# Squares of a norm in eight buffers summed together, and its scale and shift on Pool

### What is the reference?

```python
def rms_norm(x, g):
    xf = x.astype(jnp.float32)
    y = xf * lax.rsqrt(jnp.mean(xf * xf, axis=-1, keepdims=True) + EPS)
    return (y * g.astype(jnp.float32)).astype(x.dtype)

def modulate(h, shift, scale):
    return h * (1.0 + scale) + shift

def sq_relu_mlp(h, w1, w2):
    return jnp.square(jax.nn.relu(h @ w1)) @ w2

for l in range(DEPTH):
    hp = modulate(rms_norm(xp, norm_g[l, 0]), mp[0], mp[1])     # the same for xs
    ...                                                          # attention or convolution mixers
    xp = xp + mp[2] * o_p
    hp = modulate(rms_norm(xp, norm_g[l, 1]), mp[3], mp[4])
    xp = xp + mp[5] * sq_relu_mlp(hp, mlp_w1[l], mlp_w2[l])
y_prompt = rms_norm(xp, final_g)
```

### What was edited?

The squares of a norm go to eight buffers of their own (`bufs`) and are summed by eight matmuls in one go (`total`). A norm now has three parts, squares, total and scales; in the MLP the squares of norm t+2 are emitted while norm t+1 is scaled. In every norm with a scale and shift, the mixers' included, these eight instructions run on Pool as `tensor_scalar` and no longer on ScalarE as `activation`. The norms inside the mixers' projections keep their two square buffers. The last final norm has its squares among the steps of the last out block. The core of the diff (left out: the same calls at the end of the attention and convolution layers, where the squares go to other places of `arena`, and the removed lists of steps):

```diff
@@ -607,12 +606,12 @@
                 act.wait_ge(*xat[k][t])
                 act_square(k % 2, x[:, k, t * TS:(t + 1) * TS], ("n", m, k))
 
-            def act_naffine(m, l, half, t, dest, k):
+            def pool_naffine(m, l, half, t, dest, k):
                 grp = 0 if t == 0 else 1
-                act.wait_ge(*s_der.at(l, half))
-                act.wait_ge(*s_xr.at(m, k))
-                act.activation(out=dest[:, k, :], in_=ft[k % 2][:, :], func=AF.Identity, bias=dv(l, half * 3 + 1, k, grp),
-                               scale=dv(l, half * 3 + 0, k, grp)).then_inc(*s_h.up(m, k))
+                pool.wait_ge(*s_der.at(l, half))
+                pool.wait_ge(*s_xr.at(m, k))
+                pool.tensor_scalar(out=dest[:, k, :], in0=ft[k % 2][:, :], scalar1=dv(l, half * 3 + 0, k, grp),
+                                   scalar2=dv(l, half * 3 + 1, k, grp), op0=ALU.mult, op1=ALU.add).then_inc(*s_h.up(m, k))
 
...
-            def norm_steps(m, l, half, t, b, dest, guard, on_pool, sqb=None, before=()):
-                place = [b]
+            def norm_parts(m, l, half, t, bank, dest, guard, bufs, before):
 
                 def square(k):
-                    if sqb is None:
-                        eng = pool if on_pool else act
-                        i = k % 2
-                        if sq_use[i] is not None:
-                            eng.wait_ge(*sq_read(sq_use[i]))
-                        sq_use[i] = ("n", m, k)
-                        dst = sq[i]
-                    else:
-                        eng = pool if on_pool else act
-                        for p in before:
-                            eng.wait_ge(*p)
-                        dst = sqb[k]
-                    eng.wait_ge(*xat[k][t])
-                    src = x[:, k, t * TS:(t + 1) * TS]
-                    if on_pool:
-                        pool.tensor_tensor(out=dst[:, :], in0=src, in1=src, op=ALU.mult).then_inc(*s_psq.up(m, k))
-                    else:
-                        act.activation(out=dst[:, :], in_=src, func=AF.Square).then_inc(*s_sq.up("n", m, k))
-
-                def stat(k):
-                    b = place[0]
-                    if k == 0:
-                        pe.wait_ge(*ps.turn(b, "norm", m))
-                    pe.wait_ge(*(s_psq.at(m, k) if on_pool else s_sq.at("n", m, k)))
-                    src = sq[k % 2] if sqb is None else sqb[k]
-                    mm = pe.matmul(ps.banks[b][:, :], onesm[:, :], src[:, :], k == 0, k == 7)
-                    if k < 7:
-                        mm.then_inc(*s_sumsq.up("n", m, k))
-                    else:
-                        mm.then_inc(*ps.filled("norm", m))
-
-                def root():
+                    for p in before:
+                        act.wait_ge(*p)
+                    act.wait_ge(*xat[k][t])
+                    act.activation(out=bufs[k], in_=x[:, k, t * TS:(t + 1) * TS], func=AF.Square).then_inc(*s_sq.up("n", m, k))
+
+                def total():
+                    b = bank()
+                    pe.wait_ge(*ps.turn(b, "norm", m))
+                    for k in range(8):
+                        pe.wait_ge(*s_sq.at("n", m, k))
+                        mm = pe.matmul(ps.banks[b][:, :], onesm[:, :], bufs[k], k == 0, k == 7)
+                    mm.then_inc(*ps.filled("norm", m))
                     act.wait_ge(*ps.ready("norm", m))
                     act_rstd(ps.at("norm", m)[:, :], 1.0, 512, ("n", m), rstd_free())
                     rstd_use[0] = s_xr.at(m, 7)
@@ -689,8 +667,8 @@
                     dve_nproduct(m, t, k, rstd)
                     if k == 0:
                         for p in guard:
-                            act.wait_ge(*p)
-                    act_naffine(m, l, half, t, dest, k)
+                            pool.wait_ge(*p)
+                    pool_naffine(m, l, half, t, dest, k)
...
-                def all_stats():
-
-                    place[0] = b()
-                    for k in range(8):
-                        stat(k)
...
-                    steps += [lambda: None, lambda: (all_stats(), root())]
-                for k in range(8):
-                    steps.append((lambda k=k: scale(k)) if dest is not None else (lambda k=k: last(k)))
-                return steps
-
-
+                finish = scale if dest is not None else last
+                return [lambda k=k: square(k) for k in range(8)], total, [lambda k=k: finish(k) for k in range(8)]
+
+            def weave(n, *tracks):
+
+                slots = [[] for _ in range(n)]
+                for at, items in tracks:
+                    for i, f in enumerate(items):
+                        slots[min(int(at + i), n - 1)].append(f)
+                return slots
+
+            def square_buffers(o):
+                return [arena[:, o + k * 512:o + (k + 1) * 512] for k in range(8)]
 
             S0, S1, S2, S3, S4, SH = 18688, 22784, 10240, 14336, 0, 4096
...
                         for l_, g_ in ada[2 * g:2 * g + 2]:
-                            pe_adaln(l_, g_, 7)
+                            pe_adaln(l_, g_, 7 if g_ % 2 == 0 else 3)
...
+                sqm = square_buffers(26880)[0:6] + [arena[:, o:o + 512] for o in (8192, 8704)]
+                sqf = square_buffers(S2)
+                parts = {}
+
                 def norm_here(t):
                     hm[t] = norm_id()
-                    return norm_steps(hm[t], l, 1, t, 7, hb[t], tile_guard[t], False)
+                    before = h1_guard if t == 2 else [ps.ready("norm", hm[t - 1])]
+                    parts[t] = norm_parts(hm[t], l, 1, t, lambda: 7, hb[t], tile_guard[t], sqm, before)
+                    return parts[t]
 
                 def norm_next(t):
                     hn[t] = norm_id()
+                    before = [ps.ready("norm", hm[4] if t == 0 else hn[t - 1])]
                     if nx == DEPTH:
-                        return norm_steps(hn[t], nx, 0, t, 7, None, (), False)
-
-                    o = (S0, S1)[t]
-                    dest = tile_at(o) if nx % 2 == 0 else (cv_h, cv_hc)[t]
-                    return norm_steps(hn[t], nx, 0, t, 7, dest, [ps.ready("h1", l, 35 + slots.index(o), 3)], False)
-
+                def first_block(t):
+
+                    if t == 0:
+                        sq = norm_here(2)[0]
+                        return weave(4, *[(i, scales1[2 * i:2 * i + 2]) for i in range(4)], *[(i, [f]) for i in range(4) for f in sq[2 * i:2 * i + 2]])
+                    _, total, scales = parts[t + 1]
+                    tracks = [(0, [total]), (1, scales)]
+                    if t + 2 < NT:
+                        tracks.append((3, norm_here(t + 2)[0]))
+                    return weave(12, *tracks)
+
+                n_next = {0: 2, 1: 1, 2: 2, 3: NT}[l]
+                begin = 4 if l == 1 else 1
+
+                def last_block(t):
+
+                    n = 12 if t < NT - 1 else 8
+                    tracks = []
+                    if 0 < t <= n_next:
+                        _, total, scales = parts[t - 1]
+                        tracks += [(0, [total]), (begin, scales)]
+                    if t < n_next:
+                        tracks.append((n - 8, norm_next(t)[0]))
+                    return weave(n, *tracks)
+
+                plan = {("h", 0): lambda: first_block(0)}
+                for t in range(1, NT - 1):
+                    plan[("h", t)] = lambda t=t: first_block(t)
+                for t in range(NT - 1):
+                    plan[("h", 36 + t)] = lambda t=t: last_block(t)
+                plan[("o", 39)] = lambda: last_block(NT - 1)
+                todo = []
 
                 def slot():
-                    if left[0] > 0:
-                        for _ in range(-(-len(todo) // left[0])):
-                            todo.pop(0)()
-                        left[0] -= 1
+                    if todo:
+                        for step in todo.pop(0):
+                            step()
 
                 for kind, k in blocks:
                     if (kind, k) in plan:
-                        make, left[0] = plan[(kind, k)]
-                        todo.extend(make())
+                        assert not todo
+                        todo.extend(plan[(kind, k)]())
                     if kind == "h":
                         hidden(k, slot)
                     else:
@@ -849,7 +847,8 @@
                             pool_load_side((l + 1) // 2, ps.ready("out", l, 0, 7))
                 assert not todo
                 if nx == DEPTH:
-                    for step in norm_next(NT - 1):
+                    _, total, scales = parts[NT - 1]
+                    for step in [total] + scales:
                         step()
                 return hn, ps.ready("out", l, len(seq) - 1, 7)
...
@@ -1107,6 +1102,7 @@
                         if not last:
                             for k in ks:
                                 dve_nproduct(hm[t + 1], t + 1, k, ps.at("norm", hm[t + 1]))
```

(90 more changed lines are left out.)

7 lines of the change are left out of this document (removed).

### What did one profiled run look like?

One profiled execution on the slowest core, in us unless ns is written; L12 is line 12 of the kernel. 1 busy time (PEld: TensorE's weight loads), 2 busy tenths in 40 slices (PEclk: granted clock), 3 DMA queues, 4 the chain that ended last, 5 costly groups with the idle time before them and its releaser, 6 DMA issues.

```text
span 4797.0 us, 56583 instructions; the slowest of 8 cores (4775.4 to 4797.0 us)
## 1 busy us (share of the span) xinstructions
PE 4190.0 (87%) x22470; PEld 1812.0 (38%) x22470; DVE 2499.1 (52%) x3839; ACT 2113.0 (44%) x2848; POOL 170.2 (4%) x321
## 2 busy tenths in 40 slices
PE   4878887699997886999988888877999889789997
PEld 2423333244443432444433233323444333334443
DVE  2533464456564454565555345545665534456666
ACT  4457988511114445111145688963111344531113
POOL 1000000000000110000000000000000011000000
PEclk9989999999999999999999999999999999899999
DMA  7111100032421120323212000011234122201112
GB/s 179 36 31 19 35 1 9 18 71 44 81 53 38 38 64 9 71 45 62 53 40 45 1 1 1 2 26 36 49 59 88 27 48 46 46 18 36 27 27 88
DMA packets 53112, 199.77 MB, mean 42 GB/s; under 512 B 9456, under 2 KB 21808, under 8 KB 35184
## 3 DMA queue, kind: packets, MB, share of 16 engines
q0 software_dynamic: 29456, 167.32, 17.9%
q1 hardware_dynamic: 23392, 28.84, 2.1%
HBM read 307.17 MB, written 12.19 MB: 67 GB/s over the span
## 4 chain that ended last, share of the span: by engine, by line
PE 74%; ACT 10%; DVE 7%; DMA 4%; issue 4%; SPq 0%; ACTq 0%; POOL 0%; DVEq 0%; POOLq 0%
PE bank L181 74%; DVE ft L187 3%; DMA ring<-wstream 3%; ACT ft L184 3%; DVE x L193 3%; ACT sq L184 2%; ACT pt L184 2%; ACT arena L184 1%; DVE arena L187 1%; DMA cv_rep<-cv_u 1%; DMA x<-xT 1%; DVE fin L193 0%; DVE arena L196 0%; SPq L205 0%; ACT rstd L184 0%
## 5 line engine op out<-in xcount | busy, mean ns | idle before, releaser
L181 PE MATMUL bank<-arena,ring 128*128 128x512 bf16 x12240 | 2799.1, 384 | 215.7 <-ACT arena L184 115.6
L181 PEld LDWEIGHTS bank<-arena,ring 128*128 128x128 bf16 x12240 | 1192.9, 99 | 1711.6 <-issue 208.7
L193 DVE SCALAR_TENSOR_TENSOR x<-bank,mod,x 128x512 f32<-128x512 f32 x1600 | 1180.0, 749 | 405.3 <-PE bank L181 321.7
L184 ACT ACTIVATE ft<-bank 128x512 f32<-128x512 f32 (+2 forms) x766 | 456.9, 597 | 1878.7 <-PE bank L181 1865.8
L187 DVE TENSOR_TENSOR arena<-ft 128x512 bf16<-128x512 f32 (+1 forms) x752 | 519.7, 691 | 914.8 <-ACT ft L184 910.6
L184 ACT ACTIVATE pt<-bank,negc 128x1024 bf16<-128x1024 f32 x512 | 553.4, 1109 | 86.8 <-PE bank L181 85.2
L181 PE MATMUL bank<-arena 96*128 96x512 bf16 (+5 forms) x1760 | 433.8, 362 | 101.7 <-ACT pt L184 67.7
L184 ACT ACTIVATE sq<-bank,negc 128x1024 bf16<-128x1024 f32 (+1 forms) x256 | 284.4, 1111 | 55.8 <-PE bank L181 55.4
L181 PE MATMUL bank<-pt,arena 128*128 128x512 bf16 (+5 forms) x1172 | 296.7, 364 | 0.8 <-ACT ft L184 0.7
L181 PE MATMUL bank<-sq,onesm 128*128 128x512 bf16 x328 | 127.2, 403 | 143.7 <-ACT sq L184 138.9
L181 PEld LDWEIGHTS bank<-arena 96*128 96x128 bf16 (+1 forms) x1760 | 116.0, 97 | 344.7 <-ACT pt L184 168.9
(11 more groups left out here) (100 smaller groups left out, 1940.0 us busy)
## 6 DMA issues: line engine op xcount, KB each, us to landing
ring<-wstream POOLq DMA_DIRECT2D x134, 1024.0 KB, 9.0
x<-xT POOLq DMA_DIRECT2D x5, 2048.0 KB, 40.7
yT<-fin SPq DMA_DIRECT2D x40, 256.0 KB, 2.1
cv_rep<-cv_u SPq DMA_DIRECT2D x128, 67.5 KB, 2.1
cv_rep<-cv_u POOLq DMA_DIRECT2D x128, 67.5 KB, 2.1
rope_t<-ropeA SPq DMA_DIRECT2D x8, 512.0 KB, 4.2
cv_rep<-cv_u SPq DMA_DIRECT2D x32, 71.5 KB, 2.1
cv_rep<-cv_u POOLq DMA_DIRECT2D x32, 71.5 KB, 2.0
```

The costliest lines, as they stand in the source:

```text
L181: return self.hang(self.handle.matmul(out, lhsT=lhsT, rhs=rhs, start=start, stop=stop, skip_group_check=True))
L184: return self.hang(self.handle.activation(**kw)) if self.live else Blank()
L193: return self.hang(self.handle.scalar_tensor_tensor(**kw)) if self.live else Blank()
```

### How fast was the old version?

| | before |
|---|---|
| median of 3 runs | 4808.19 us (4799.39 to 5135.41) |
| profiled execution, its own time | 4798.12 us |
| its span on the slowest core | 4797.0 us |
| spans of the 8 cores | 4775.4 to 4797.0 us |
| granted TensorE clock, mean by core | 0.964 to 0.968 of full speed |
| TensorE matmul busy | 4190.0 us, 87% |
| VectorE busy | 2499.1 us, 52% |
| ScalarE busy | 2113.0 us, 44% |
| Pool busy | 170.2 us, 4% |
| chain that ended last | TensorE 74%, ScalarE 10%, VectorE 7%, DMA 4% |

### Faster or slower?

New time over old: 0.9712, so faster.

| | before | after |
|---|---|---|
| median | 4803.12 us (4797.23 to 5312.14, 10 runs) | 4662.32 us (4657.02 to 5327.65, 9 runs) |
| ratio, after to before | | 0.9712, 95% interval 0.9701 to 0.9723 |
| profiled execution, its own time | 4798.12 us | 4663.24 us |
| its span on the slowest core | 4797.0 us | 4662.2 us |
| TensorE / VectorE / ScalarE / Pool busy | 4190.0 / 2499.1 / 2113.0 / 170.2 us | 4170.5 / 2507.1 / 1872.2 / 506.9 us |

The change makes the kernel 2.9% faster.

The account below looks back on a forecast made before the run. TensorE waiting for the next tile's norm was taken as the bound in each MLP's first third. Gains of 108, 40 and 5 us less 40 us given back made about 113 us net: 4695 us, range 4630 to 4775.

Parts of the forecast that it names:

- What bounds the kernel there: First third of every MLP: TensorE waits for the next token tile's norm, 27.5 us from one wait to the next.
- 108 us from the beginnings: First third of every MLP: 3 norms in each of 4 layers gain 9 us each, 108 us in sum.
- 45 us from the ends: Ten norms for the next layer lose 4 us stalls on squares, 40 us; the last norm's earlier squares give 5 us.
- 18.5 us for a norm in the MLP: Start of an MLP: chain of sum, Ln, Exp, eight products and Pool instructions takes 18.5 us with handovers, against 27.5 us.
- The pace: Scaling in the MLP: product and Pool instruction hardly overlap, so each of eight steps takes 1.7 us.
- 40 us given back wherever the scaling stands bare: Before each MLP, at the kernel's start and in mixers' projections: slower scaling costs 8 x 0.5 us for some 10 norms.
- Slower if a step of Pool took too long: Every norm: a 2.5 us Pool scale-and-shift makes 3.2 us a step, 29 us a norm, about 4900 us; slower 0.09.

### Why was the prediction right?

The forecast was 4695 us (4630 to 4775) and faster; it came to 4662 us, a gain of 138 us (2.88% of 4803 us) where 113 us were forecast. The main cause of the gain is that a norm no longer holds up the first blocks of an MLP as long as before: its squares are ready ahead and its scaling starts earlier. In the first eight pairs of blocks of the four MLPs core 3 gains 92.5 us, at the ends of the MLPs 46.4 us.

- **What bounds the kernel there, TensorE waiting for the next tile's norm: right.** A pair of blocks with a norm beside it took 27.5 us for about 16 us of matmuls; it takes 20.1 us now. Waits on squares at the first MLP's beginning went from 12.6 us to none, those on scale and shift from 24.8 to 14.8 us.
- **108 us from the beginnings, 45 us from the ends: the places are right, and the sum fits partly by luck.** The beginnings gave 92.5 us. The 45 us for the ends were 46.4 us, but spread otherwise: the five norms at the ends of the first three MLPs gave about 35 us where 20 us were forecast, and the final norms about 12 us where 25 us were.
- **18.5 us for a norm in the MLP: it took 20.1 us, with both halves of the sum off, in opposite directions.** Sum, Ln, Exp and handovers were put at about 5 us. The first product starts 8.3 us into the pair, as the sum stands behind a group of matmuls that run mostly at the 1.2 GHz level (8 in 3.00 us, against 1.89 us at 2.4 GHz), and the product stands behind a squaring of VectorE. The pace was put at 1.7 us a step and is 1.26 us, and the reason given for it, that product and Pool hardly overlap, is not what sets it: VectorE's product and the residual addition behind it take 1.26 us without a pause, and a step took the same 1.26 us with scale and shift on ScalarE. Product and Pool do exclude each other in part: an instruction of Pool takes 0.77 us alone and 1.27 us beside a product. That just fits into the step, where 0.68 + 1.0 us had been reckoned.
- **40 us given back wherever the scaling stands bare, as Pool is slower: this step failed.** The kernel's start and the attention layers lost nothing (the ends of the two attention layers gained 21.9 us). All the loss is in the convolution layers. At 44.4 us it is near the 40 us by chance, as its main cause is another than Pool's slowness: its scale and shift stands in Pool's order behind 16 issues of DMA copies, 8.55 us, the product waits 7.38 us for its buffer, the residual waits behind the product, and TensorE waits 10.63 us for a bank. On ScalarE TensorE waits 1.03 us there; of the 9.6 us more, 7.4 us are the product's wait, and only the rest can be Pool's slower pace. With those norms alone back on ScalarE the loss was gone (-0.5 us). Against it stand gains that the sum had not held: 21.9 us at the ends of the two attention layers, 11.6 us at the start of the convolution layers and 11.2 us spread over the rest. These 44.7 us, less the 15.5 us by which the beginnings fell short and some 3 us of the other terms, are the 25 us or so by which the forecast was too careful. The time came out close because misses in both directions met.
- **Slower if a step of Pool took too long: the mechanism is real, and its price was put too low.** The forecast gave 4900 us for a step of 3.2 us. With each scale and shift done twice the step was 2.12 us and the kernel took 4859.28 us, slower than before. From 1.26 to 2.12 us it thus lost 196 us; carried on in proportion (an estimate) a step of 3.2 us would give about 5100 us.

How the parts share the gain, which the prediction did not separate: eight buffers and the head start without Pool gave a ratio of 0.9728; Pool without them gave nothing in all (4809.35 us beside 4800.47 us), as 46.7 us lost in the convolution layers ate up what it gained elsewhere; eight buffers and Pool without the head start gave 0.9805. On top of the buffers and outside the convolution layers Pool is worth 45 us (4679.72 against 4634.68 us). Part of this, some 18 us in the MLPs, is that it takes waits for products out of ScalarE's order, where each held up a ReLU; about 20 us come from the ends of the attention layers, where the cause is not isolated. With the convolution's loss taken off, little of it is left: buffers and head start alone (0.9728, 0.9675 to 0.9782) cannot be told from the whole change (0.9712, 0.9701 to 0.9723). The sum in one go, which gives the change its name, is a cost: with the head start kept and the eight matmuls spread between the others the kernel took 4633.33 us, ratio 0.9653 (0.9630 to 0.9676) against 0.9712 (0.9701 to 0.9723), since the sum is then done before the pair that needs it begins.

### What carries over to other kernels?

When a chain of small instructions feeds the next block of matmuls, start it a block earlier before making any link of it faster: here one block of head start was worth about 60 us, and 3.4 us more of it made a pair of blocks 3.4 us shorter (29 us in the whole kernel, 12 such pairs). Before work is moved to an idle engine, read what else stands in that engine's order at that place: an engine that only issues DMAs is busy for 8.6 us with 16 of them, and whatever waits for the moved work waits that long too. Reckon the pace of a chain from all that each engine does in a step, and not only from the chain's own links: here VectorE's residual addition belonged to it. And an engine's time alone is not its price beside another: look whether the two take turns.

### What did the runs show of the hardware?

- A scale and shift of 128x512 from float32 to bf16 takes Pool 0.77 us alone and 1.27 us beside a VectorE product of two SBUF operands; ScalarE takes 0.81 us with the same work (812 ns mean before). The waiting can fall on either side: beside Pool, VectorE's squaring took 0.97 us instead of 0.69 us, and where Pool had started 0.5 us ahead its products took 0.82 us instead of 0.68 us while Pool kept 0.77 us. It shows as a longer instruction and not as idle time.
- Beside a residual addition of VectorE, which reads one of its inputs from PSUM, a scale and shift on Pool took 0.77 us and the addition 0.74 us, both as alone.
- A product and a residual addition of VectorE in turn, 128x512 each, start 0.60 and 0.66 us apart, though the profile gives them 0.68 and 0.74 us.
- The 16 DMA issues of one copy took Pool 8.55 us, 0.53 us each.
- The granted clock of a pair of blocks was 1.00 where TensorE waited 0.5 us in front of it, 0.92 where it waited 2.1 us and 0.85 where it waited 6.3 us; but in the kernel before it was 0.93 behind a wait of 5.4 us, so the wait in front alone does not settle it. Behind the wait of 2.1 us the first 8 matmuls took 3.00 us, against 1.89 us for 8 at the 2.4 GHz level.
